# Router, experts and norms of a two-block network: new order of the routing, norms moved into the experts' phase, and idle products on TensorE

### What does this kernel compute?

```python
# first block, its second layer: routed experts (8 experts, each token goes to 2)
x = x + g_f[:, None, :] * moe_swiglu(adaln(x, ffn_norm_g[l], sh_f, sc_f), moe_router, moe_w1, moe_w3, moe_w2)
x = rmsnorm(x, final_norm_g)
# second block, start
hc = modulate(rmsnorm_2(ctx, norm_mix), csh_a, csc_a)      # 256 context tokens
hx = modulate(rmsnorm_2(x, norm_mix), sh_a, sc_a)
... = project_tokens(hc, w_in, ...); ... = project_tokens(hx, w_in, ...)
```

### What does the change do?

The router's weights are loaded at the kernel's start. The norm of the second mixer now ends with seven products that nobody reads, as the first one's did. The routing gets such products as well (2, 2 and 4 in three places), does both tokens' membership ahead of the combining weights, and interleaves the turning of the tokens with the numbering. The gate and rank rows are no longer spread by products: they are stored to DRAM, and two DMAs read them back onto all partitions during the experts. The context and its constants are loaded from within the routing. The context's squares and sum lie ahead of the first expert. The first gather takes 128 slots unless the expert is large. phase_second_load and phase_second_norms are gone: their norm of the tokens lies at the end of the experts' phase, with the second norm's mean taken from the same squares weighted by g1 squared, and 12 unread products. xT is multiplied by the first norm's factor in phase_second.

```diff
+                sp.dma_start(K.wr[:], A["moe_router"][0].rearrange("(k p) n -> p k n", p=P)).then_inc(K.wr_in, 16)
...
-                    K.mod[l][:, 0, 24:32], busy=7 if l == 0 else 0)
+                    K.mod[l][:, 0, 24:32], busy=7)
...
+                def idle(n):
+
+                    for _ in range(n):
+                        pe.matmul(K.ps[:, 5, :], K.a("ident"), K.a("alibi")[:, 0:512], start=True, stop=True)
+
+                def numbers(r):
+
+                    pe.wait_ge(s("member"), r + 1)
+                    for T in range(r, NT):
+                        pe.matmul(K.ps[:, 3, T * NE:(T + 1) * NE], before[:, r, T * P:(T + 1) * P], M.member[:, r, 0:NE],
+                                  start=(r == 0 and T == 0), stop=(r == T), skip_group_check=True)
+                    return pe.matmul(K.ps[:, 3, 2 * NE:3 * NE + 1], K.a("ones"), M.member[:, r, :], start=False,
+                                     stop=(r == NT - 1), skip_group_check=True)
+
+                pe.wait_ge(K.wr_in, 16)
                 for T in range(NT):
-                    for r in range(NT):
-                        mm = pe.matmul(K.ps[:, 3, T * NE:(T + 1) * NE], before[:, r, T * P:(T + 1) * P],
-                                       M.member[:, r, 0:NE], start=(r == 0), stop=(r == NT - 1))
-                for r in range(NT):
-                    mm = pe.matmul(K.ps[:, 3, 2 * NE:3 * NE + 1], K.a("ones"), M.member[:, r, :],
-                                   start=(r == 0), stop=(r == NT - 1))
-                mm.then_inc(s("numbers"), 1)
+                    for k in range(KT):
+                        mm = pe.matmul(K.ps[:, T, 0:NE], K.hT[:, k, T * P:(T + 1) * P], K.wr[:, k, :],
+                                       start=(k == 0), stop=(k == KT - 1))
+                    mm.then_inc(s("logits"), 1)
+                turn(0)
+                turn(1)
+                idle(2)
+                pe.wait_ge(s("const"), 16)
+                numbers(0)
+                turn(2)
+                numbers(1).then_inc(s("numbers"), 1)
+                turn(3)
+                idle(2)
                 pe.wait_ge(s("combine"), NT)
-                pe.wait_ge(s("rank"), 1)
                 for T in range(NT):
                     pe.transpose(K.ps[0:NE, 2, T * P:(T + 1) * P], m[:, T, 7, :], K.a("ident"))
+                pe.wait_ge(s("rank"), 1)
                 for T in range(NT):
                     mm = pe.transpose(K.ps[0:NE, 2, L + T * P:L + (T + 1) * P], M.rank[:, T, 0:NE], K.a("ident"))
                 mm.then_inc(s("rows"), 1)
-                pe.wait_ge(s("rows_out"), 1)
-                pe.wait_ge(s("hk"), 2 * NT)
-                for x in range(NE):
-                    if x >= 4:
-                        pe.wait_ge(s("gate"), x - 3)
-                        pe.wait_ge(s("rankB"), x - 3)
-                    for j in range(2):
-                        mm = pe.matmul(K.ps[:, 4 * j + x % 4, 0:L], M.c("pick")[0:NE, x * P:(x + 1) * P], rows[:, j, :],
-                                       start=True, stop=True)
-                        mm.then_inc(s("spread"), 1)
+                idle(4)
...
-                act.dma_start(wr[:], A["moe_router"][0].rearrange("(k p) n -> p k n", p=P)).then_inc(s("wr"), 16)
-                act.wait_ge(s("wr"), 16)
-                act.dma_start(M.cc[:], A["const_c"]).then_inc(s("wr"), 16)
+                act.dma_start(M.cc[:], A["const_c"]).then_inc(s("const"), 16)
+                act.dma_start(normalised(K.context), A["ctxT"].rearrange("(k p) t -> p k t", p=P)).then_inc(K.second_in, 16)
+                act.dma_start(K.cb_[:], A["const_b"]).then_inc(K.second_in, 16)
+                act.activation(warm[:], K.eps[:], ACT.Exp)
+                for T in range(NT):
+                    act.wait_ge(s("gap"), T + 1)
+                    act.activation(e[:, T, 1:2], e[:, T, 0:1], ACT.Exp).then_inc(s("exp"), 1)
                 for i in range(NT * 2):
                     T, q = i // 2, i % 2
                     act.wait_ge(s("turned"), i + 1)
                     act.activation(M.hk[:, T, q * 512:(q + 1) * 512], K.ps[:, 6 + q, :], ACT.Copy).then_inc(s("hk"), 1)
-                for T in range(NT):
-                    act.wait_ge(s("gap"), T + 1)
-                    act.activation(e[:, T, 1:2], e[:, T, 0:1], ACT.Exp).then_inc(s("exp"), 1)
                 act.wait_ge(s("rows"), 1)
-                act.activation(rows[:], K.ps[0:NE, 2, :].rearrange("p (j t) -> p j t", j=2), ACT.Copy)\
-                   .then_inc(s("rows_out"), 1)
-                for x in range(NE):
-                    act.wait_ge(s("spread"), 2 * x + 1)
-                    act.activation(M.gate[:, x * L:(x + 1) * L], K.ps[:, x % 4, 0:L], ACT.Copy).then_inc(s("gate"), 1)
+                act.activation(M.rows[:], K.ps[0:NE, 2, :].rearrange("p (j t) -> p j t", j=2), ACT.Copy)\
+                   .then_inc(s("rows_made"), 1)
+                act.wait_ge(s("rows_made"), 1)
+                act.dma_start(K.rows_out[:].rearrange("j e t -> e j t"), M.rows[:]).then_inc(K.rows_in, 16)
...
                 dve.wait_ge(s("numbers"), 1)
-                dve.tensor_copy(kind[:, 3, :], K.ps[0:1, 3, 2 * NE:3 * NE + 1])
+                dve.tensor_copy(M.rank[:, :, 0:NE], K.ps[:, 3, 0:NT * NE].rearrange("p (t e) -> p t e", t=NT))\
+                    .then_inc(s("rank"), 1)
+                link(dve.tensor_copy(kind[:, 3, :], K.ps[0:1, 3, 2 * NE:3 * NE + 1]))
...
-                for x in range(NE):
-                    dve.wait_ge(s("spread"), 2 * x + 2)
-                    dve.tensor_copy(M.rankB[:, x * L:(x + 1) * L], K.ps[:, 4 + x % 4, 0:L]).then_inc(s("rankB"), 1)
...
+        g2 = sb("g2", [P, 2, KT])
+        spare = pick_out[:, 0:4, :]
+        sq = u_sb[:].rearrange("p r (k t) -> p (r k) t", t=L)
+        sc = h[:].rearrange("p r (k t) -> p (r k) t", t=L)
...
-                gather(0, L)
+                first_kind = pe.value_load(M.kind[0:1, 0:1], min_val=0, max_val=3)
+                by_kind(first_kind, lambda N: gather(0, N), [(2, P), (3, L)])
+                for k in range(KT):
+                    pe.wait_ge(s("context_sq"), k + 1)
+                    mm = pe.matmul(K.ps[:, 0, 0:L], K.a("ones"), sq[:, k, :], start=(k == 0), stop=(k == KT - 1))
+                mm.then_inc(s("total"), 1)
...
+                pe.wait_ge(s("xg_act"), NE * 2 + 2)
+                pe.wait_ge(s("xg_dve"), NE * 2 + 2)
+                pe.wait_ge(s("gained"), 1)
+                for k in range(KT):
+                    pe.wait_ge(s("sq"), k + 1)
+                    mm = pe.matmul(K.ps[:, 4, 0:L], K.a("ones"), sq[:, k, :], start=(k == 0), stop=(k == KT - 1))
+                mm.then_inc(s("total"), 1)
+                for k in range(KT):
+                    mm = pe.matmul(K.ps[:, 5, 0:L], g2[:, 0, k:k + 1].to_broadcast([P, P]), sq[:, k, :], start=(k == 0),
+                                   stop=(k == KT - 1))
+                mm.then_inc(s("total"), 1)
+                for _ in range(12):
+                    pe.matmul(K.ps[:, 7, :], K.a("ident"), K.a("alibi")[:, 0:512], start=True, stop=True)
...
+                act.wait_ge(K.second_in, 32)
+                for k in range(KT):
+                    act.activation(sq[:, k, :], cT[:, k, :], ACT.Square).then_inc(s("context_sq"), 1)
                 take_tokens(0)
+                act.wait_ge(s("total"), 1)
+                act.activation(K.factor[:, 0, :], K.ps[:, 0, 0:L], ACT.Sqrt, bias=K.eps[:, 0:1], scale=1.0 / D)\
+                   .then_inc(s("context_root"), 1)
...
+                act.activation(K.factor[:, 1, 0:1], K.eps[:], ACT.Sqrt)
+                for k in range(KT):
+                    act.wait_ge(s("added"), (NE - 1) * KT + k + 2)
+                    act.activation(sq[:, k, :], K.xT[:, k, :], ACT.Square).then_inc(s("sq"), 1)
+                act.wait_ge(s("total"), 2)
+                act.activation(K.factor[:, 1, :], K.ps[:, 4, 0:L], ACT.Sqrt, bias=K.eps[:, 0:1], scale=1.0 / D)\
+                   .then_inc(s("root"), 1)
+                act.wait_ge(s("mean"), 1)
+                act.activation(spare[:, 2, :], spare[:, 0, :], ACT.Sqrt, bias=K.eps[:, 0:1]).then_inc(s("root2"), 1)
+                for k in range(KT):
+                    act.wait_ge(s("normed"), k + 1)
+                    act.activation(K.hT[:, k, :], sq[:, k, :], ACT.Identity, bias=shift[:, k:k + 1])
+                for k in range(KT):
+                    act.wait_ge(s("context_normed"), k + 1)
+                    act.activation(cT[:, k, :], sc[:, k, :], ACT.Identity, bias=cshift[:, k:k + 1])
...
+                link = Link(dve, s("chain"))
                 pick_tokens(0)
+                dve.sem_inc(s("h0"), 1)
+                link(dve.tensor_tensor(g2[:, 0, :], g1, g1, ALU.mult))
+                dve.tensor_tensor(g2[:, 1, :], g1, gain, ALU.mult).then_inc(s("gained"), 1)
+                take_tokens(0)
+                dve.wait_ge(s("context_root"), 1)
                 dve.sem_inc(s("added"), 1)
```

(142 more changed lines are left out.)

### Where does the old version spend its time?

The page is one execution under the profiler, slowest core; times in us unless marked ns, Lnnn a source line. Parts: engine busy times, 40 slices in busy tenths (PEclk is TensorE's granted clock), DMA queues, the critical chain, the costliest instruction groups (busy, mean ns, idle before and its releaser), DMA issues. The chain is left out here.

```text
span 2251.2 us, 38298 instructions
## 1 busy us (share of the span) xinstructions
PE 2063.6 (92%) x16590; PEld 1442.5 (64%) x16591; DVE 692.3 (31%) x1260; ACT 470.7 (21%) x951; POOL 0.2 (0%) x4
## 2 busy tenths in 40 slices
PE   6999999999978999999987889987996999799998
PEld 3787878877875564455633235632565887578887
DVE  1684324236622120121121221121214464631112
ACT  1333000023321111111122221121213214620001
POOL 0000000000000000000000000000000000000000
PEclk8999999999987999999999999999998899999999
DMA  9664676646322987879989999989995382034440
GB/s 367 217 231 146 228 275 242 228 157 219 112 92 96 373 321 266 302 271 356 360 337 405 409 405 373 369 328 405 378 385 195 124 298 84 1 108 137 167 162 26
DMA packets 221874, 560.06 MB, mean 249 GB/s; under 512 B 12816, under 2 KB 112016, under 8 KB 212240
## 3 DMA queue, kind: packets, MB, share of 16 engines
q1 hardware_dynamic: 215856, 550.22, 66.7%
q10 hardware_dynamic: 5856, 7.36, 1.0%
HBM read 556.50 MB, written 1.05 MB: 248 GB/s over the span
## 5 line engine op out<-in xcount | busy, mean ns | idle before, releaser
L1720 PE MATMUL ps<-ring,experts_xg 128*32 128x256 f32 (+1 forms) x6144 | 305.5, 355 | 21.6 <-issue 8.5
L1341 PE MATMUL ps<-hT,ring 128*128 128x256 f32 x1408 | 313.7, 381 | 10.7 <-DMA ring<-in_ffn_w 8.3
L1341 PEld LDWEIGHTS ps<-hT,ring 128*128 128x128 f32 x1408 | 267.6, 191 | 53.9 <-DMA ring<-in_ffn_w 12.2
L1720 PEld LDWEIGHTS ps<-ring,experts_xg 128*32 128x32 f32 x6144 | 192.0, 111 | 129.0 <-issue 24.1
L1972 DVE TENSOR_TENSOR experts_h<-experts_h,experts_u 128x1024 f32<-128x1024 f32 (+1 forms) x64 | 67.0, 1089 | 604.0 <-ACT experts_h L1926 604.0
L1712 PE MATMUL ps<-ring,experts_xg 128*64 128x512 f32 (+1 forms) x768 | 158.7, 551 | 36.2 <-DMA ring<-in_moe_w 25.4
L1354 PE MATMUL ps<-ffn_h,ring 128*128 128x256 f32 x704 | 159.0, 379 | 0.0
L653 PE MATMUL ps<-hT,ring 128*128 128x256 f32 (+1 forms) x704 | 140.8, 386 | 7.5 <-PEq L354 6.4
L1354 PEld LDWEIGHTS ps<-ffn_h,ring 128*128 128x128 f32 x704 | 133.7, 190 | 18.1
L1712 PEld LDWEIGHTS ps<-ring,experts_xg 128*64 128x64 f32 x768 | 52.6, 137 | 138.3 <-issue 86.6
L1779 PE MATMUL ps<-ring,experts_hT 128*32 128x256 f32 x2304 | 132.8, 379 | 5.2 <-issue 5.2
(11 more groups left out here) (435 smaller groups left out, 2228.6 us busy)
## 6 DMA issues: line engine op xcount, KB each, us to landing
ring<-in_moe_w SPq DMA_DIRECT2D x336, 1024.0 KB, 7.6
ring<-in_ada_w SPq DMA_DIRECT2D x48, 1024.0 KB, 7.4
ring<-in_w_in SPq DMA_DIRECT2D x33, 1024.0 KB, 7.3
ring<-in_ffn_w SPq DMA_DIRECT2D x33, 1024.0 KB, 10.2
ring<-in_w_ada SPq DMA_DIRECT2D x24, 1024.0 KB, 7.1
ring<-in_w_up SPq DMA_DIRECT2D x22, 1024.0 KB, 5.1
ring<-in_w_out SPq DMA_DIRECT2D x12, 1024.0 KB, 7.8
ring<-in_w_down SPq DMA_DIRECT2D x11, 1024.0 KB, 5.0
```

What stands on the lines that cost most here:

```text
L1341: mm = pe.matmul(up(i, j), w[:, k, (i % CT) * P:(i % CT + 1) * P], K.hT[:, k, :], start=(k == 0), stop=(k == KT - 1))
L1720: mm = pe.matmul(K.ps[32 * j:32 * j + 32, 4 + a // 512, a % 512:a % 512 + cw], xg[:, k, 32 * t:32 * t + 32], w[:, kk, cw * c:cw * (c + 1)] ...
```

### How long did it take before?

| | us |
|---|---|
| time, median of 3 (lowest to highest) | 2249.32 (2245.16 to 2259.11) |
| the profiled execution's own time | 2253.01 |
| its span in the profile | 2251.2 |
| TensorE matmul busy | 2063.6 (92%) |
| VectorE busy | 692.3 (31%) |
| ScalarE busy | 470.7 (21%) |
| mean granted TensorE clock | 0.972 |

### What was expected?

At both ends of the experts TensorE was taken to wait on chains of small steps, then run at its lower clock. Savings of 25 us ahead and 23 behind, 48 from 2249, gave 2201 us, 2188 to 2217 in 8 of 10 cases.

### What happened to the run time?

Faster: a run takes 1.3% less time than it did.

The changed kernel takes 2221.27 us (median of 4 runs, 2220.55 to 2224.76); the kernel before, timed beside it, 2251.32 us (median of 4). The ratio is 0.9868 with a 95% interval of 0.9834 to 0.9901: faster by 1.3%, or 30 us, where 48 had been forecast. The profiled execution took 2221.25 us, its span is 2219.5 us, and the mean granted clock is 0.984 where it was 0.972. TensorE is busy for 2061.6 us (93%), VectorE for 687.7 (31%), ScalarE for 466.9 (21%). TensorE's busy time is nearly the same, though work did go: its unread products fill 24.6 us of it (6.17, 2.48, 1.88, 3.60 and 10.46 us), so all the rest is busy 26.6 us less than before, 14.02 of these the spreading and 6.4 the first gather.

The account below looks back on a forecast made before the run.

Parts of the forecast that it names:

- The stretch from the sum of the norm ahead of the routing to the first expert product: Norm's sum to first expert product, 57.8 us before: first expert would start near 686, 25 us saved.
- logits and gather at full clock: In the routing: logits take 3.5 us in place of 2 of waiting and 7; first gather 10.2 to about 3.8.
- From the residual's end to the gate projections: Behind the experts: two phase changes, a pass of squares and xT's rescaling go; gates start about 1731, 14 us saved.
- the twelve unread products begin at 1720: Behind the experts, residual done at 1716.09: twelve idle products fill 1720 to 1731, ahead of the gate projections.
- the two gate groups take 7 us in place of 13.6: After the twelve idle products: gate groups take 7 us, not 13.6, and the projections behind them save 2 more.
- an expert loop disturbed by the new code: Instruction fetches or loads disturbed, eight experts each pay 8 to 10 us: about 2270 us; slower overall given 0.02.
- The milder miss: Clock falls in the routing after all, or a context load holds up first tokens: about 2220 us; no separate chance.

### Why was the prediction right about the routing and wrong about the sum?

The change made the kernel faster by 30 us where 48 were forecast, and 2221 us lies above the range of 2188 to 2217.

*What carried the gain: right in size.* The stretch from the sum of the norm ahead of the routing to the first expert product was forecast to shrink by 25 us and shrank by 24.1, from 57.78 to 33.69. The main cause of the measured outcome is the shorter chain in this stretch, and within it the removal of the products that spread the gate and rank rows: put back into the changed kernel, in place of the store, the two loads and the last four unread products, they made the stretch 45.71 us, 12.0 longer. Of these, 10.2 lie where the spreading stands; the other 1.8 are a gather at a lower clock, which came without the spreading too. The new order of the routing (the table for the exponential loaded early, memberships and counts ahead of the combining weights) gives about 7 us: from the logits to the copy of the rows 20.21 us before, and 13.28 in the changed kernel without unread products, both at half clock. The weights that are there beforehand give 2.2 (9.34 to 7.12).

*The clock in the routing: the wrong reason for part of it.* The forecast had logits and gather at full clock, held by the unread products. The logits did begin at 1.00, but the clock fell to 0.50 as they ended, near 666 us, and rose again only in the next wide products. It mattered little: with all unread products taken out the stretch took 35.34 us, and in four executions with them 33.69 to 35.51; the whole kernel took 2225.96 us, at a ratio to the kernel before of 0.9864 where the change with its products has 0.9868. The products give faster logits and, in two of the four executions, a gather at full clock (3.83 us; 5.46 in the other two), and take most of it back by standing in TensorE's queue.

*Behind the experts, the chain: the step that was mis-sized.* From the residual's end to the gate projections a saving of 14 us was forecast and 8.9 came (29.09 to 20.15); that it comes from the two phase changes and the steps that went is read from the two traces, as no run undid this part alone. The step at fault is the one that had the twelve unread products begin at 1720, 3.9 us behind the residual's end. They began 9.3 us behind it (1703.59 less 1694.27). A start 3.9 us behind it leaves room for little more than one of the two sums, as if the first had been done with the squares. In fact TensorE is in the scattering until 1693.35, takes up the sums 1.64 us later, idles 1.35 us among them, and both sums take their full time behind the residual's end, about 3.5 us each. The same two gaps stand in every kernel that was profiled with this code (1.44 to 1.82, and 0.67 to 1.62 us); what TensorE does in them no run showed, so the cause of this part stays open.

*The gate projections: the step that failed.* The forecast had the twelve products keep the clock up, so that the two gate groups take 7 us in place of 13.6 and the projections behind them save 2. The clock fell about 3 us into the gates: they took 10.9 us in place of 13.65, and the projections behind them began at 0.50. From the gates' start to the context's projection the time went from 22.89 to 20.73 us: 2.2 saved and not 9 (2.2 in the kernel with the spreading put back and 5.4 in that with the router's weights loaded later, where this code is the same). With the first projections, of 256 columns, put ahead of the gates, the clock stayed at 1.00 through them (7.14 us) and fell only in the gates behind, in the one execution of it. So it was neither a set time after the twelve products nor the pause of 0.4 us behind them that ended the full clock, but what ran there. The kernel before had shown as much: in its gates TensorE was busy for all of 1746 to 1758 and stayed at 0.50. The Trainium skill, page "TensorE: Matmul & The Clock Gate", Part 1, says that the clock is set by how busy the engine has been; the trace agrees where TensorE paused (without unread products the logits began at 0.50 after a pause of 7.13 us), and differs in the gates, where the profile shows TensorE busy for all of 1718 to 1725 at 0.50. There the measurement decides.

*Left out of the sum.* The forecast put the start and the end at nothing; the start got 2.4 us longer and the time behind the context's first projection 1.2. With the router's weights loaded later the norm's sum ended at 652.14 us, with them at the start between 655.7 and 659.3 in five executions; so their place in the queue costs something at the start, of which 0.8 us is placed (the first mixer's first product, 37.92 to 38.74). The 1.2 us were not pursued.

*The rivals.* The forecast named an expert loop disturbed by the new code, at 8 to 10 us for each expert. The loop stayed as it was, 1005.02 and 1004.89 us, and took 1007.1 to 1009.9 in the five other profiles with its code. The milder miss that was named, a clock that falls in the routing after all, at about 2220 us, hits the time by luck: the clock did fall in the routing, at little cost, and what was missing lies behind the experts.

### What carries over to other kernels?

Where an engine waits on a chain of small steps, take steps off the chain first; the unread products in the routing gained nothing here that stands out of the spread (35.34 us without any, 33.69 to 35.51 with them), since they stand in the queue ahead of real ones. Before counting on a clock that such products hold, look at what follows them, and in the trace at hand at the clock of that very work while TensorE is busy with it: here the gates and the spreading had stood at 0.50 through 12 and 13 us without a gap. For sums behind a loop, count from where the engine leaves the loop, not from when the data is there.

### What was unexpected of the hardware?

- TensorE's clock fell to half with the engine at work: in gate products of 16 columns about 3 us after they began (about 5 us in another execution of the same gates, with the router's weights loaded later), and about 2 us into spreading products on 8 rows, which took 12.50 us for 32 instructions though they began at 1.00. It fell at the end of logits of 8 columns too, but 1.11 us of pause lay ahead of these, and no run tells the two apart.
- In the kernel before, the clock did not rise in such work: 0.50 through 13 us of the spreading and 12 us of the gates, with TensorE busy without a gap.
- Three products of 512 columns among four groups of narrow ones did not keep the clock; 32 instructions of 256 columns did, for 7.14 us.
- The same code met another clock from one execution to the next: a first gather of 128 slots took 3.83 us in two executions, at full clock, and 5.46 in two others, where the clock fell as the gather began after a pause of 2.1 us. Where the clock was mostly at half it took 6.35; 256 slots had taken 10.21.
